# Residual rows loaded in place, and the first samples' attention scores moved ahead of the attention loop

**Profiler page.** One profiled execution on the slowest core, in us unless ns is written; L12 is line 12 of the kernel. 1 busy time (PEld: TensorE's weight loads), 2 busy tenths in 40 slices (PEclk: granted clock), 3 DMA queues, 4 the chain that ended last, 5 costly groups with the idle time before them and its releaser, 6 DMA issues.

```text
span 1384.3 us, 26620 instructions; the slowest of 8 cores (1355.7 to 1384.3 us)
## 1 busy us (share of the span) xinstructions
PE 1216.1 (88%) x9590; PEld 667.1 (48%) x9590; DVE 669.3 (48%) x1671; ACT 513.3 (37%) x1058; POOL 168.3 (12%) x172
## 2 busy tenths in 40 slices
PE   3668887998958888989989599799999999999997
PEld 1234343454436666734446444355554445555443
DVE  2333455555536776546579846523332223333355
ACT  2544524454326666533468633321111001111222
POOL 1000020101035666310000010010001000000000
PEclk9988978999968888589999789999999999999999
DMA  9773470300173445355557879358735003952022
GB/s 185 164 171 96 101 133 1 41 10 10 28 118 94 98 107 117 73 144 157 128 166 205 235 193 230 111 101 140 125 61 84 1 1 57 160 97 31 31 107 109
DMA packets 122495, 145.99 MB, mean 105 GB/s; under 512 B 16686, under 2 KB 96830, under 8 KB 122335
## 3 DMA queue, kind: packets, MB, share of 16 engines
q1 hardware_dynamic: 69263, 109.67, 28.5%
q0 software_dynamic: 53104, 34.62, 18.8%
HBM read 160.87 MB, written 19.17 MB: 130 GB/s over the span
## 4 chain that ended last, share of the span: by engine, by line
PE 74%; DMA 8%; DVE 7%; issue 5%; ACT 3%; SPq 1%; DVEq 0%; ACTq 0%; POOL 0%; POOLq 0%
PE ps L406 40%; PE ps L2595 12%; PE ps L407 6%; DMA u_d<-upad_bu 3%; PE ps L1245 3%; DMA wk_wk<-w_mk 1%; PE ps L1799 1%; PE ps L471 1%; PE ps L854 1%; DVE Kt_at L2378 1%; DMA gam_m<-pr 1%; PE ps L1506 1%; PE ps L2446 1%; DMA qb_qb<-q_d 1%; PE ps L1518 1%
## 5 line engine op out<-in xcount | busy, mean ns | idle before, releaser
L406 PE MATMUL ps<-hT_m,wsl_m 128*128 128x512 bf16 (+1 forms) x840 | 181.2, 357 | 13.7 <-DMA wsl_m<-w_in 7.3
L2577 ACT ACTIVATE sgf_f<-ps 128x416 f32<-128x416 f32 (+1 forms) x110 | 56.6, 515 | 330.3 <-PE ps L407 330.3
L2586 DVE TENSOR_TENSOR aT_f<-ps,sgf_f 128x416 bf16<-128x416 f32 (+1 forms) x110 | 64.7, 588 | 217.5 <-PE ps L407 217.5
L2595 PE MATMUL ps<-wdn_f,aT_f 128*128 128x512 bf16 (+1 forms) x748 | 162.1, 379 | 3.4 <-DVE aT_f L2586 2.1
L406 PE MATMUL ps<-hT_m,wg_f 128*128 128x416 bf16 (+1 forms) x770 | 153.5, 340 | 0.7 <-ACTq L415 0.7
L406 PE MATMUL ps<-hT_m,wu_f 128*128 128x416 bf16 (+1 forms) x770 | 153.5, 340 | 0.0
L406 PEld LDWEIGHTS ps<-hT_m,wsl_m 128*128 128x128 bf16 x840 | 72.6, 102 | 93.2 <-issue 32.5
L2595 PEld LDWEIGHTS ps<-wdn_f,aT_f 128*128 128x128 bf16 (+1 forms) x748 | 71.6, 97 | 93.6 <-issue 8.8
L406 PEld LDWEIGHTS ps<-hT_m,wg_f 128*128 128x128 bf16 x770 | 75.5, 98 | 60.6 <-issue 2.3
L406 PEld LDWEIGHTS ps<-hT_m,wu_f 128*128 128x128 bf16 x770 | 75.7, 98 | 59.9 <-issue 1.4
L2604 DVE TENSOR_TENSOR x_x<-ps,x_x 128x512 f32<-128x512 f32 (+1 forms) x68 | 46.8, 689 | 73.1 <-PE ps L2595 73.1
(11 more groups left out here) (358 smaller groups left out, 2123.9 us busy)
## 6 DMA issues: line engine op xcount, KB each, us to landing
Kt_at<-cmk SPq DMA_DIRECT2D x32, 512.0 KB, 5.3
Vt_as<-cmv SPq DMA_DIRECT2D x32, 512.0 KB, 7.0
Z_bu<-u_d SPq DMA_DIRECT2D x64, 135.0 KB, 3.2
xin_b<-x_p SPq DMA_DIRECT2D x16, 512.0 KB, 10.1
xr_xr<-x_p SPq DMA_DIRECT2D x16, 512.0 KB, 6.4
y_p<-x_x SPq DMA_DIRECT2D x16, 512.0 KB, 2.6
wdn_f<-w_down POOLq DMA_DIRECT2D x4, 1408.0 KB, 17.5
wg_f<-w_gate POOLq DMA_DIRECT2D x10, 512.0 KB, 7.2
```

The costliest lines, as they stand in the source:

```text
L406: pe.e.matmul(out, lhsT=lhs(kc), rhs=rhs(kc), start=(kc == 0), stop=False)
L2577: act.e.activation(out=sgf[q % 3][:, 0:n], in_=ps[2 * (q % 3)][:, 0:n], func=AF.Silu).then_inc(*up("act_f", "sg", q))
L2586: dve.e.tensor_tensor(out=aT[:, f, t0:t0 + n], in0=ps[2 * (q % 3) + 1][:, 0:n], in1=sgf[q % 3][:, 0:n], op=ALU.mult).then_inc(*up("dve_f", ...
L2595: ins = pe.e.matmul(ps[6 + half][:n, :], lhsT=aT[:, k, t * 128:t * 128 + n], rhs=wdn[half][:, k, :], start=(k == 0), stop=(k == 10))
```

**Old kernel.**

| | before |
|---|---|
| time, median of 3 | 1383.38 us (1383.12 to 1384.11) |
| the profiled execution | 1385.88 us; span of its slowest core 1384.3 us |
| busy in the span: TensorE, VectorE, ScalarE | 88%, 48%, 37% |
| TensorE's share of the chain that ended last | 74% |
| VectorE busy, 694 to 742 us and 742 to 795 us | 40.19 of 48 us and 45.39 of 53 us |
| TensorE busy, the same stretches | 43.25 and 39.45 us |
| granted TensorE clock, the same stretches, and 795 to 803 us | 1.00, 0.82, 0.50 |
| DMA share, 680 to 694 us | 0.96 |
| idle of VectorE before a score, for a query broadcast | 4.2 us in 2 waits |

**Computes.**

```python
def decoder_layer(x, conv_buf, sc_buf, s0, mem_k, mem_v, ...):
    y, conv_buf, sc_buf, s = parallel_mixer(rms_norm(x, norm_mix), ...)   # ends with [c, d] @ w_out
    x = x + y
    x = x + memory_attend(rms_norm(x, norm_mem_q), mem_k, mem_v, w_mq, w_mo)
    x = x + swiglu(rms_norm(x, norm_ffn), w_gate, w_up, w_down)
    return x, conv_buf, sc_buf, s

def memory_attend(h, mem_k, mem_v, w_mq, w_mo):       # 4 heads of 256, 256 memory tokens
    q = (h @ w_mq).reshape(bsz, seq, MEM_HEADS, MEM_HD)
    s = jnp.einsum('blhd,bmhd->bhlm', q, mem_k) * (MEM_HD ** -0.5)
    pr = jax.nn.softmax(s, axis=-1)
    o = jnp.einsum('bhlm,bmhd->blhd', pr, mem_v)
    return o.reshape(bsz, seq, MEM_HEADS * MEM_HD) @ w_mo
```

**Change tried.** The rows of x go from DRAM straight into `x1`, where the sum is stored, and the add reads them there; the four buffers `xr` are gone. The buffers `ptb1`, `pbf1` and `qb` are placed elsewhere. SyncE issues the keys and queries of samples 0 and 1 at the end of `sp_out` and those of the other samples after the last tile of the output projection, as before. VectorE makes the scores of samples 0 and 1 in the last two steps of `dve_out`, that of sample 2 ahead of the attention loop, that of sample 3 behind the first maximum, and then one a step up to step 12 (before: steps 1 to 16).

```diff
--- before.py
+++ after.py
@@ -349,11 +349,10 @@
     wo = [Alloc(nc, off_hT + 4 * TT * 2 + i * 8192, off_cT, "wo%d" % i).t([128, 8, 512], BF16, "wo") for i in
           range(2)]
     x1 = Alloc(nc, mX, mXe, "x").t([128, NT + 1, 1024], F32, "x1")
-    B = Alloc(nc, off_zs, off_zs + 16384, "xr")
-    xr = [B.t([128, 1024], F32, "xr%d" % i) for i in range(4)]
     B = Alloc(nc, m_w, off_top, "ds")
     wq = [B.t([128, 8, 512], BF16, "wq%d" % i) for i in range(2)]
     qtok = B.t([16, 1024], BF16, "qtok")
+    off_vt = B.off
     vtS = B.t([16, 512], F32, "vtS")
     AH = Alloc(nc, off_cT, mX, "h")
     kmT = AH.t([128, 8, 256], BF16, "kmT")
@@ -366,12 +365,14 @@
     msm = [B.t([128, 16], F32, "msm%d" % i) for i in range(2)]
     pbf = [B.t([128, 1024], BF16, "pbf0")]
     B = Alloc(nc, m_w + 16384, off_top, "at2")
-    ptb = [B.t([128, 8, 128], BF16, "ptb%d" % i) for i in range(2)]
-    pbf += [B.t([128, 1024], BF16, "pbf1")]
+    ptb = [B.t([128, 8, 128], BF16, "ptb0")]
     ex = [Alloc(nc, off_gam, off_junk, "ex").t([128, 1024], F32, "ex0"),
           Alloc(nc, off_junk, off_hT, "ex").t([128, 1024], F32, "ex1")]
-    Bq = Alloc(nc, off_nxn + 2048, off_hT, "qb")
-    qb = [Bq.t([128, 1024], BF16, "qb%d" % i) for i in range(2)]
+    Bn = Alloc(nc, off_nxn + 2048, off_hT, "at3")
+    ptb += [Bn.t([128, 8, 128], BF16, "ptb1")]
+    pbf += [Bn.t([128, 1024], BF16, "pbf1")]
+    Bq = Alloc(nc, off_vt, off_top, "qb")
+    qb = [Bq.t([128, 1024], BF16, "qb%d" % i) for i in (1, 0)][::-1]
     wmo = [Alloc(nc, off_cT + 8192, mX, "wm").t([128, 8, 512], BF16, "wmo0"),
            Alloc(nc, m_w, off_top, "wm").t([128, 8, 512], BF16, "wmo1")]
     B = Alloc(nc, mXe, m_w, "as0")
@@ -2039,9 +2040,11 @@
         sp.wait_ge(*on("pool_d", "dT", NT - 1))
         sp.e.dma_start(out=gam[:], in_=pr_d[:, PR_GMQ:PR_GMQ + 1024]).then_inc(*up16("gam", 2))
         for i, t in enumerate(OUT):
+            if t == NT:
+                sp.wait_ge(*on("dve_ds", "dT"))
             if i >= 4:
                 sp.wait_ge(*on("dve_o", "x1", i - 4))
-            sp.e.dma_start(out=xr[i % 4][:rows(t), :], in_=x_tile(t)).then_inc(*up16("xr%d" % (i % 4), i))
+            sp.e.dma_start(out=x1[:rows(t), t, :], in_=x_tile(t)).then_inc(*up16("xr%d" % (i % 4), i))
             if i == 6:
                 sp.wait_ge(*on("act_ds", "vt"))
                 sp.e.dma_start(out=vn_d[:, :], in_=vtS[:, :]).then_inc(*up16("vnd"))
@@ -2049,6 +2052,8 @@
         sp.e.dma_start(out=q_d[:, :], in_=qtok[:, :]).then_inc(*up16("qtd"))
         sp.wait_ge(*on("qtd"))
         sp.wait_ge(*on("vnd"))
+        for s in range(2):
+            sp_key(sp, s)
 
     def pool_wk(pool):
         load3(pool, wk[0][:, :, :], w_mk, 0, 512, "wk0", 0)
@@ -2158,7 +2163,7 @@
                     hs = slice(half * 512, (half + 1) * 512)
                     dve.wait_ge(*on("pe_o", "mm", step, half))
                     ins = dve.e.tensor_tensor(out=x1[:n, t, hs], in0=ps[2 + (step % 2) * 2 + half][:n, :],
-                                              in1=xr[step % 4][:n, hs], op=ALU.add)
+                                              in1=x1[:n, t, hs], op=ALU.add)
                 ins.then_inc(*up("dve_o", "x1", step))
             t = out_at(step - 1)
             if t is not None:
@@ -2171,6 +2176,8 @@
             t = out_at(step - 3)
             if t is not None and (J2 + step - 3) % 2 == 1:
                 norm_evict_dve(dve, J2 + step - 3, rows(t), t * 128, h2T)
+            if step >= OS - 2:
+                dve_score(dve, step - OS + 2)
 
 
     def sp_b(sp):
@@ -2180,7 +2187,7 @@
         sp.e.dma_start(out=kmT[:], in_=km_d.rearrange("c p m -> p c m")).then_inc(*up16("kmd"))
         sp.wait_ge(*on("dve_o", "x1", NT))
         sp.wait_ge(*on("pe_n", "tp", J2 + NT))
-        for s in range(NS):
+        for s in range(2, NS):
             sp_key(sp, s)
 
     def pool_b(pool):
@@ -2346,13 +2353,14 @@
 
     def dve_attn(dve):
         dve.wait_ge(*on("pe_n", "tp", J2 + NT))
+        dve_score(dve, 2)
         for step in range(NT + 3):
             if step < NT:
                 dve_at0(dve, step)
             if 0 <= step - 1 < NT:
                 dve_at1(dve, step - 1)
-            if 0 <= step - 1 < NS:
-                dve_score(dve, step - 1)
+            if step + 3 < NS:
+                dve_score(dve, step + 3)
 
 
     def sp_key(sp, s):
```

**Estimate beforehand.** VectorE was taken to set the pace of the last cross-attention steps. A saving of 5.0 - 0.5 + 0.3 = 4.8 us gave 1378.6 us, with a range of 1373.5 to 1382.5 us.

**After the run.** Change in run time: -0.34%.

| | before | after |
|---|---|---|
| time, median of 16 runs | 1383.43 us | 1380.8 us |
| ratio of after to before | | 0.9966 (0.9950 to 0.9981) |
| granted TensorE clock, from the maximum of step 13 to the barrier's end, slowest core (range of the eight) | 0.56 (0.56 to 0.77) | 0.93 (0.75 to 0.94) |
| waits of the scores for a query broadcast, range over the eight cores | 2.1 to 4.6 us | 9.2 to 13.6 us |

The ratio is a saving of 4.7 us (2.6 to 6.9), and the kernel is faster.

A forecast was written before the change was run, and what follows sets the result against it.

The forecast's parts named there:

- The end of the loop: Last attention steps: 2.9 us saved over steps 13 to 15 and about 2.1 us behind the last exponential, together 5.0 us.
- The pace without a score: Last cross-attention steps: a step without a score was estimated at 4.4 us, with about 4.0 us of ScalarE work.
- The front: Start of the attention: three scores made ahead fall mostly into VectorE's idle time; 0.5 us charged.
- the free part: First maximum: some 3.2 us of delay costs nothing, as ScalarE takes up the first exponential only at 699.67 us.
- The later wait for a query: In the attention: a 4.2 us wait for a query broadcast should mostly stay; 0.3 us of it counted as gain.
- The loads of x: The x loads change only their target and stay 17, which costs nothing.
- The strongest way to the other side: Start of attention: late keys and queries delay the first maximum by 8 us, giving 1387 us; chance of slower 0.08.

**Why the prediction was right in its total and wrong in two of its terms.**

The forecast was 1378.6 us against 1383.38, a saving of 4.8 us; measured was 4.7 us (2.6 to 6.9), and 4.3 us when the same kernel was run again.

**The main cause** is that VectorE no longer sets the pace of the last steps of the attention. With the last four scores simply left out of the old kernel, and nothing made earlier, the time fell by 8.3 us (ratio 0.9940, 0.9916 to 0.9965), and every maximum up to step 13 stayed in its place within 0.9 us. With the loads in place but the scores in their old order, every place in the attention stayed within 0.6 us (ratio 0.9986, 0.9969 to 1.0002). So the saving comes from where the scores are made, not from the in-place loads.

Where the 4 to 5 us come from, in means over 16 cores each (the old order: the kernel before and the loads in place alone; the new one: the change and its repetition), counted from VectorE's scaling of the last tile of the output projection (us):

| stretch | old | new | gained |
|---|---|---|---|
| to the first maximum | 15.2 | 18.9 | -3.7 |
| from there to step 8 | 48.1 | 46.9 | +1.3 |
| step 8 to step 13 | 32.8 | 34.1 | -1.3 |
| step 13 to step 15 | 11.8 | 7.2 | +4.7 |
| step 15 to the last probabilities | 6.2 | 5.5 | +0.7 |
| to the samples' maximum, through the barrier | 8.9 | 7.5 | +1.5 |
| to the first feed-forward product | 102.3 | 101.5 | +0.8 |
| sum | 225.3 | 221.5 | +3.9 |

The gains are worked out before rounding.

Point by point:

- **The end of the loop: 5.0 us forecast, 5.4 measured.** The pace without a score was put at 4.4 us a step, by ScalarE's work. From step 13 to 14 the maxima came 3.29 us apart on all 16 cores, little more than VectorE's own 3.1 us of work, as one maximum can run ahead of ScalarE. From 14 to 15 it was 3.29 us on seven cores and 4.0 to 4.8 us, near the forecast pace, on nine. So the two intervals gave 4.7 us and not 2.9. ScalarE's pace came out behind the last maximum: VectorE waited 2.01 us there for the last exponential, and this piece gave 0.7 us and not 2.1. The sum was right, its split was not.
- **The front: 0.5 us forecast; measured 3.7 us at the first maximum and 2.5 us still at step 8. This step failed.** The prediction saw that the score of sample 2 stands ahead of the first maximum and that its data are asked for late. It held 3.2 us of delay of the first maximum to be free and charged 0.5 us beyond that. A delay of 3.7 us is what came on average, after 3.7 to 7.7 us of waiting for the query broadcast on the 16 cores. What failed is the free part: by step 8 only 1.3 us of the delay had been absorbed, 1.6 us on the ten cores whose granted clock stayed at 1.00 and 0.8 us on the six that had 0.93 to 0.96. On the profiled core 2.2 us of delay was free indeed: the table load ahead of the first exponential stood 20.1 us behind the scaling in both kernels, and the maximum of step 8 came 0.2 us late. From step 2 on next to nothing can absorb a delay. The maxima of the kernel before come 5.87 us apart in most of these steps, VectorE's 3.10 and 2.77 us of work without a gap, and TensorE's own work fills 5.79 us of each step:

```profile
729.95 1.67 PE L406 MATMUL ps<-h2T_h,wq_ds 128*128 128x512 bf16 x7
...
730.58 1.28 DVE L2241 TENSOR_REDUCE msm_at<-ps 128x1 f32<-128x512 f32 x2
...
735.74 1.67 PE L406 MATMUL ps<-h2T_h,wq_ds 128*128 128x512 bf16 x7
...
736.45 1.29 DVE L2241 TENSOR_REDUCE msm_at<-ps 128x1 f32<-128x512 f32 x2
```

- **The later wait for a query: a gain of 0.3 us forecast, a loss of 1.6 us measured. This term failed too.** Between steps 8 and 13 the scores waited 2.9 us on average in the old order and 4.5 us in the new. The whole loss in that stretch is this wait: without it the old order takes 29.9 us there and the new one 29.5. It coincides with the second half of w_mo, which GpSimd asks for 74 to 76 us behind the scaling in the old order and 74 to 79 us in the new. In the new order the query that SyncE asks for next landed 9.9 to 16.5 us after its issue. Why the wait grew was not tested.
- **The clock: not in the sum at all, about 2.3 us measured, 1.5 us through the barrier and 0.8 us behind it.** From the maximum of step 13 to the barrier the granted TensorE clock was 0.56 before and 0.93 after on the slowest cores, and 0.64 and 0.85 in the mean of the eight. While VectorE set the pace, TensorE was busy 14.87 of 26.60 us there although it ran at half clock for most of it, and seven matmuls behind the barrier took 3.03 us. After, they took 1.67. Extra matmuls in the old kernel, with VectorE's work unchanged, brought the clock to 0.89, cut the way through the barrier from 9.4 to 7.7 us and the stage behind it from 102.4 to 100.4 us (medians). This shows that the clock alone shortens both stretches. The gain through the barrier is firm: on the 14 cores of all profiles that were granted 0.50 on that way it took 9.37 to 9.38 us, and 7.14 us on the two of the old order that were granted 0.98. The gain behind it is not: it was 1.4 us in the first profile of the change and 0.2 us when the same kernel was run again. What the clock is worth in the time of the slowest core stays open: the kernel with the extra matmuls measured 1.0005 (0.9986 to 1.0024).
- **The loads of x cost nothing that the traces show**, as forecast.

The forecast was thus right in total by luck: the missing gain of the clock (2.3 us) in part paid for the missed losses of the front and the later wait. Up to step 13 the change loses 3.7 us, and with the 5.4 us of the loop's end and the 2.3 us of the clock 3.9 us are left (worked out before rounding), against 5.0 - 0.5 + 0.3 = 4.8 us. The strongest way to the other side, a first maximum 8 us late and 1387 us, named the right mechanism: the first maximum was up to 6.4 us later than the usual 15.1 us. It did not come to that total, as the delay was 3.7 us on average and not 8.

Was the early score of sample 2 a mistake? With it put behind the first maximum, the first maximum came back to 15.9 us behind the scaling and step 13 came 0.6 to 1.9 us sooner, but step 13 then held a score, and the feed-forward stage began 1.7 to 2.9 us later than with the change (ratio 0.9977 against 0.9969 on the same chip). By the traces the fourth sample brings at least what its wait costs; the times do not tell the two apart. With the first half of w_mo loaded later the first wait shrank to 3.7 to 5.3 us, new waits stood behind it, and step 13 stayed 100.5 us behind the scaling. The query of sample 2 stands in SyncE's queue behind two key loads of its own sample, which landed 5.2 and 6.7 us after their issue; asking for the query first, or for these keys earlier, was not tried, nor was any other way to have the 8.3 us without the 3.7 us.

**What to carry to other kernels.**

Where one engine does side work in every step of a loop, look at the steps in which the others have the least to do. Here one score cost next to nothing in a full step (VectorE's work 5.87 us with it, TensorE's 5.79 us) and 1.1 to 2.6 us in a thin one (5.87 us in place of 3.29 to 4.8), so such work is better moved out of the thin steps; no run took a score out of a full step to confirm the first of these numbers. The full steps then have no room left for a delay that arises ahead of them. Count also what TensorE's clock does in and behind the thin steps: here the way through the barrier took 9.4 us at half clock and 7.1 us near full clock. And before work is put ahead of the first item of a critical chain, look up when its data can be asked for and how full the DMA is then; idle time of the engine is not free if the data are not there.

**What the runs showed of the hardware.**

- The granted clock was 1.00 through steps 0 to 8 in the kernel before, fell near step 12, was 0.56 on average from step 13 through the barrier on the slowest core (0.56 to 0.77 on the eight) while TensorE worked in short pieces between waits, and stayed at 1.00 again only behind the barrier, where TensorE was busy 19.80 of 20 us. The first fall did not come from the steps without a query projection alone: TensorE had just stood idle for probabilities that came late, as VectorE had waited for a query broadcast. In the kernel before the clock was 0.50 from 772.5 to 789.5 us, and again from 793.0 to 806.5 us, behind further waits. In the kernel after it was 0.50 from 775.0 to 785.0 us and then 1.00 to the end of the barrier. TensorE's idle time at the first fall, before and after:

```profile
773.67 1.01 PE L2278 MATMUL ps<-idb_m,pbf_at 128*128 128x128 bf16 x8 [4.86 <-DVE pbf_at L2269]
```

```profile
780.07 1.01 PE L2285 MATMUL ps<-idb_m,pbf_at 128*128 128x128 bf16 x8 [8.57 <-DVE pbf_at L2276]
```

- Eight more matmuls of 128x512 in each of five steps of the kernel before kept the clock at 0.89 from step 13 through the barrier.
- In the new order the early delay went with a lower clock too: on the four cores of the profiled execution that waited 6.8 us or more for the query of sample 2, the clock from 15 to 63 us behind the scaling was 0.93 to 0.96, and 1.00 on the other four. When the kernel was run again, it was 0.93 on two of the three cores that waited 7.3 us or more and 1.00 on the third.
- A broadcast of one row of 2 KB to 128 partitions took 7.3 us from its issue to its use, behind GpSimd's loads and two key loads of 512 KB in its own queue, and some 16 us around 760 us, next to the second half of w_mo, by the chain of the kernel after:

```profile
757.50 16.19 DMA qb_qb<-q_d
```

- The part ahead of the attention differed between cores and executions by up to 33 us (the scaling of the last tile at 648.5 to 681.9 us over all profiles), whatever the kernel, while the way from the first feed-forward product to the end took 477.4 to 478.8 us on all of them.
